# Routing queries for two heads at a time in a hybrid decoder layer with product-key experts

## The chip, the cores and the metric

The kernel runs on one core of a Trainium2 chip. The metric is device time in microseconds (us) of one execution. The engines are TensorE (PE; its weight loads are shown as PEld), VectorE (DVE), ScalarE (ACT), GpSimd (POOL) and SyncE (SP). DMA transfers run on 16 DMA engines, which all queues share: SP issues the plain loads, GpSimd the indirect gathers.

## The reference

One decoder layer on x of 512 tokens and 1024 features, float32: token mixing (four heads of gated linear attention and eight heads of stick-breaking attention, one output projection), a layer norm, then a product-key expert layer and a second layer norm. The expert layer, cut to what matters here:

```python
qry = (xt @ w_query).reshape(T, 8, 2, 128)              # w_query: 1024 x 2048
scores = einsum('thpc,hpnc->thpn', qry, sub_keys)       # two halves of 128 keys per head
s_top, i_top = top_k(scores, 16)
cand = s_top[:, :, 0, :, None] + s_top[:, :, 1, None, :]  # 16 x 16 sums
best, pos = top_k(cand.reshape(T, 8, 256), 16)
idx = chosen pair (i, j) as i * 128 + j                 # one of 16384 experts
gate = softmax(best)
out = sum over 8 heads and 16 experts of gate * gelu(expert_u[idx] . x) * expert_v[idx]
```

So each token reads 128 experts' rows, and each expert's row has 2 x 1024 floats (8 KB).

## The kernel before

**Blocks and ticks.** The 512 tokens are four blocks b of 128 tokens, one per partition. For each block, 128 gathers (one expert per token each, 1 MB: `L560`) fetch rows into a ring of 8 slots. A tick handles two of them: VectorE takes the dot product with x (`dots`, L1275), ScalarE makes gelu times gate and a scaled diagonal matrix (`weigh`, L1032 to L1042), TensorE adds the value rows through that diagonal matrix into PSUM (`values`, L809); some rows are added by VectorE in place of TensorE (`add`, L1288). Every block has 64 ticks, and tick t of it belongs to head t // 8. GpSimd issues a gather when its slot has been used up, and the first of a head's 16 when that head is `routed`.

**Order by hand.** All engines walk through one list, `PLAN`, each taking the steps it knows, so the order on each engine is written out by hand. `opening()` is the part before the ticks: the projections of block 0, its attention, and its first heads' routing. `window(b)` says in which tick of block b each other step stands: in block 0 the second pass of the projections for the other 384 tokens (`p2`, groups gg, qs, ks, vs with 8 steps each, in ticks 1 to 24), then the attention of block b+1 (`z`, `log`, `sums`, `w`, `av`, `mix`), its layer norm and `turn_x1`/`copy_x1T` in ticks 45 and 46. In a tick stand the dots, these steps, `weigh`, `values` and the adds of the tick before.

**Routing a head.** Twelve steps, `ROUTE`, one per tick, beginning 16 ticks before the head's own first tick: `query` (TensorE, 8 products with 256 columns of w_query, L778), `copy_q` (ScalarE, L1005), `query_T` (two transposes, L784), `copy_qT` (L1011), `scores` (two products, L792), `copy_scores` (VectorE, L1211), `top_1` and `top_2` (VectorE, the 16 largest of each half with their places, L1214 to L1221), `best` (sums and the 16 largest of 256, L1231), `gate_exp` (ScalarE), `pick` and `routed` (VectorE; the indices and gates). All products and copies use one PSUM bank (`ROUTE_BANK`); float32 products take two passes, so 8 products are 16 records in the trace. Heads 0 and 1 of block 0 are asked for in the opening, head 1's first eight steps there under head 0's route and between the state updates (`su`, `state`) of the linear attention.

**Weight pieces.** w_query, w_out and the w_in of the second pass come in pieces of 1 MB (L463), in the order in which the plan uses them (`PIECES`), through three buffers (`WST = 3`): SP waits until piece n has been used and then loads piece n+3:

```python
if step in ("mix", "query") or (step == "p2" and arg[1] % 4 == 3):
    n = PIECE_AT[step, (arg[0], arg[1] - 3) if step == "p2" else arg]
    if n + WST < len(PIECES):
        sp_eng.wait_ge({"mix": mixed, "query": q_done, "p2": p2_done}[step], ORD[step, arg])
        load_piece(n + WST)
```

A piece of w_query is all 1024 rows by 256 columns (rows of 1 KB in memory), one of w_in is 512 rows by 512 columns (2 KB), one of w_out 256 rows by 1024 (4 KB). A group of the second pass has two pieces, here called gg0 and gg4 and so on.

Of the kernel before, what the change touches and what calls it, by code (L numbers as in the profile page):

```python
# [8 lines left out]
ACT = mybir.ActivationFunctionType  # L9
AX_X = mybir.AxisListType.X  # L10

P = 128
D = 1024
SEQ = 512
NB = SEQ // P
KC = D // P
# [4 lines left out]
PH, NKEYS, TOPK = 8, 128, 16  # L21
# [64 lines left out]
for _n, (_b, _par, _c) in enumerate(SB_TILES):  # L86
# [12 lines left out]
AV_BANK = 6  # L99
SU_BANK = 7  # L100

ROUTE = ["query", "copy_q", "query_T", "copy_qT", "scores", "copy_scores", "top_1", "top_2", "best", "gate_exp",
         "pick", "routed"]
QUERY_LEAD = 16
X1T_AT = 45
PASS_2_AT, LINEAR_AT, TURN_AT, STICK_1_AT = 1, 1, 26, 26


def tile_steps(i):
# [3 lines left out]
def opening():  # L113

    plan = [("p", (i, q)) for q in range(PARTS) for i in range(4)] + [("ev", i) for i in range(4)]
    fill = []
    for i in range(TILE_AT["vg", 1], len(TILES)):
        fill += tile_steps(i)

    def tile(g, j):  # L120
        return tile_steps(TILE_AT[g, j])

    def take(n):
        while fill and n:
            n -= fill[0][0] == "p"
            plan.append(fill.pop(0))
            while fill and fill[0][0] != "p":
                plan.append(fill.pop(0))

    plan += tile("a", 0) + tile("vg", 0)  # L130
    plan += [("u", 0), ("decay_log", 0), ("cumulate", 0)]
    plan += tile("gg", 0)
    plan += [("decay_exp", 0), ("decayed", 0)]
    plan += tile("qs", 0)
    plan += [("kst", 0), ("copy_kst", 0)] + [(step, (0, par)) for step in ("att", "mask_att") for par in range(2)]
    ks0 = tile("ks", 0)
    plan += ks0[:2] + [("su", 0), ("state", 0), ("heads_T", "qs"), ("copy_heads_T", "qs")]
    plan += ks0[2:] + [(step, (0, par)) for step in ("gla_out", "copy_gla") for par in range(2)]
    plan += [("squares", (0, 0)), ("roots", (0, 0)), ("gate", (0, 0)),
                       ("su", 1), ("state", 1)]  # L140
    vs0 = tile("vs", 0)
    plan += vs0[:1] + [("heads_T", "ks"), ("copy_heads_T", "ks")] + vs0[1:2]
    plan += [("z", 0), ("z", 1), ("log", 0), ("sp", 0), ("log", 1), ("sp", 1)]
    plan += vs0[2:] + [("turn", (0, 0)), ("copy_oT", (0, 0))]
    take(1)
    plan += [("sums", 0), ("sums", 1), ("w", 0), ("w", 1), ("mix", (0, 0)), ("av", (0, 0)), ("av", (0, 1)),
             ("copy_sb", 0), ("squares", (0, 1)), ("roots", (0, 1)), ("gate", (0, 1)), ("mix", (0, 1))]
    take(1)
    plan += [("turn", (0, 1)), ("copy_oT", (0, 1))]
    take(1)  # L150
    plan += [("mix", (0, 2)), ("mix", (0, 3)), ("load_rest", 0), ("residual", 0), ("variance", 0), ("root", 0), ("normalise", 0)]
    take(4)
    plan += [("turn_x1", 0), ("copy_x1T", 0)]
    take(1)
    for step in ROUTE:
        plan.append((step, (0, 0)))
    take(6)
    return plan, fill

# [58 lines left out]
def window(b):  # L218

    ticks, early = [[] for _ in range(TICKS)], []  # L220
    pairs = []
    if b:
        pairs += [(1, ("ffn", b - 1)), (1, ("variance2", b - 1)), (2, ("root2", b - 1)), (3, ("normalise2", b - 1)),
                  (3, ("store", b - 1))]
    pairs.append((10 if b else 0, ("acc", b)))
    if b < NB - 1:
        if b == 0:
            more, t = linear()
            more = second_pass() + more + [(t, ("load_late", 0))]
            t = STICK_1_AT  # L230
        else:
            more, t = [(1, ("load_x", b + 1))], 2
        pairs += more
        more, t1 = stick(b + 1, t)
        last, t2 = finish(b + 1, t1)
        stretch = (X1T_AT - 2 - t) / (t2 - t)
        assert stretch >= 1 or (b == 0 and t2 <= X1T_AT), (b, t2)
        stretch = max(stretch, 1)
        pairs += [(t + int((at - t) * stretch), step) for at, step in sorted(more + last, key=lambda pair: pair[0])]
        pairs += [(X1T_AT, ("turn_x1", b + 1)), (X1T_AT + 1, ("copy_x1T", b + 1))]  # L240
    heads = [(b, h) for h in range(1, PH)] + [(b + 1, 0)] * (b < NB - 1)
    for r, head in enumerate(heads):
        for i, step in enumerate(ROUTE):
            pairs.append((8 * (r + 1) - QUERY_LEAD + i, (step, head)))
    for at, step in sorted(pairs, key=lambda pair: pair[0]):
        if at >= 0:
            assert at < TICKS
            ticks[at].append(step)
        else:
            early.append((TICKS + at, step))  # L250
    return ticks, early


def make_plan():
# [8 lines left out]
    states = [(step, c) for c in range(2, 7) for step in ("su", "state")]  # L263
    for _, step in wins[0][1]:
        plan.append(step)
        if step[0] in ("copy_q", "copy_qT"):
            left_over(plan, 2)
            plan += states[:2]
            states = states[2:]
    while states:  # L270
        left_over(plan, 2)
        plan += states[:2]
# [27 lines left out]
def hybrid_layer(nc, x, xT, w_in, w_gate, b_gate, gains, w_out, ln, w_query, keysT, experts, out):  # L300
    ctx = ExitStack()
    with ctx:
# [84 lines left out]
        def wT(n):  # L387
            return sp[2 + n] if n < 2 else wT_late[n % W_BUFS]

        q_sb = rt[:, 0:256]  # L390
        qT_sb = rt[:, 256:512].rearrange("p (s t) -> p s t", s=2)
        sc = rt[:, 512:768].rearrange("p (s n) -> p s n", s=2)
        sc2 = rt[:, 768:1024].rearrange("p (s n) -> p s n", s=2)
        cand = rt[:, 1024:1280]
        cand2 = rt[:, 512:768]
        onehot = rt[:, 768:1280].rearrange("p (s k a) -> p s k a", s=2, k=TOPK)
        gates = small[:, 0:256]
        top = small[:, 256:288].rearrange("p (s k) -> p s k", s=2)
        topf = small[:, 288:320].rearrange("p (s k) -> p s k", s=2)
# [41 lines left out]
        def _(sp_eng):  # L441
# [8 lines left out]
                sp_eng.dma_start(w_buf[g], w_v[:, :, COLS[g]:COLS[g] + 512]).then_inc(w_in_sem[g], 16)  # L450

            def load_piece(i):
                step, (b, j) = PIECES[i]
                if step == "mix":
                    src = wo_v[:, 2 * j:2 * j + 2, :]
                    dst = piece[i % WST].rearrange("p (k n) -> p k n", k=2)
# [1 line left out]
                    src = w_v[:, j:j + 4, COLS[b]:COLS[b] + 512]  # L458
                    dst = piece[i % WST].rearrange("p (k n) -> p k n", k=4)
                else:  # L460
                    src = wq_v[:, :, j * QW:(j + 1) * QW]
                    dst = piece[i % WST].rearrange("p (k n) -> p k n", k=KC)
                sp_eng.dma_start(dst, src).then_inc(piece_in[i % WST], 16)  # L463

            def load_ln(dst, first, done):
# [98 lines left out]
        def _(pe):  # L564
# [199 lines left out]
                                     x_sb[b % 2][:, k * P:(k + 1) * P], ident[:])  # L764
                mm.then_inc(x1T_done, 1)

            def query(b, h):
                n = PIECE_AT["query", (b, h)]
                if h == 0:
                    pe.wait_ge(x1T_copied, b + 1)  # L770
                    if b == 0:
                        pe.wait_ge(mix_used, 1)
                if n >= 0 and (b or h):
                    pe.wait_ge(sc_copied, b * PH + h)
                pe.wait_ge(piece_in[n % WST], 16 * (n // WST + 1))
                wq = piece[n % WST].rearrange("p (k n) -> p k n", k=KC)
                for k in range(KC):
                    mm = t.matmul(bank[ROUTE_BANK][:, 0:QW], x1T[:, k, :], wq[:, k, :], start=k == 0, stop=k == KC - 1)  # L778
                mm.then_inc(q_done, 1)

            def query_T(b, h):
                pe.wait_ge(q_copied, b * PH + h + 1)
                for s in range(2):
                    mm = t.transpose(bank[ROUTE_BANK][:, s * P:(s + 1) * P], q_sb[:, s * P:(s + 1) * P], ident[:])  # L784
                mm.then_inc(qT_done, 1)

            def scores(b, h):
                pe.wait_ge(qT_copied, b * PH + h + 1)
                if (b, h) == (0, 0):
                    pe.wait_ge(keys_in, 16)  # L790
                for s in range(2):
                    mm = t.matmul(bank[ROUTE_BANK][:, s * P:(s + 1) * P], qT_sb[:, s, :],  # L792
                                  keys[:, h * QW + s * P:h * QW + (s + 1) * P], start=True, stop=True)
                mm.then_inc(sc_done, 1)

            def values(g):
# [56 lines left out]
        def _(act):  # L853
# [144 lines left out]
                                       bank[X1T_BANKS[b][i]][:].rearrange("p (k n) -> p k n", k=4), ACT.Copy)  # L998
                ins.then_inc(x1T_copied, 1)

            def copy_q(b, h):
                act.wait_ge(q_done, b * PH + h + 1)
                if b or h:
                    act.wait_ge(qT_done, b * PH + h)
                a.activation(q_sb, bank[ROUTE_BANK][:, 0:QW], ACT.Copy).then_inc(q_copied, 1)  # L1005

            def copy_qT(b, h):
                act.wait_ge(qT_done, b * PH + h + 1)
                if b or h:
                    act.wait_ge(sc_done, b * PH + h)  # L1010
                a.activation(qT_sb, bank[ROUTE_BANK][:, 0:QW].rearrange("p (s n) -> p s n", s=2),  # L1011
                             ACT.Copy).then_inc(qT_copied, 1)

            def gate_exp(b, h):
                act.wait_ge(best_ready, b * PH + h + 1)
# [71 lines left out]
        def _(dve):  # L1087
# [117 lines left out]
                v.scalar_tensor_tensor(out=y, in0=y, scalar=value[:], in1=ln_sb[:, 1, :],  # L1205
                                       op0=ALU.mult, op1=ALU.add).then_inc(done, 1)

            def copy_scores(b, h):
                dve.wait_ge(sc_done, b * PH + h + 1)
                st.wait()  # L1210
                v.tensor_copy(sc, bank[ROUTE_BANK][:, 0:QW].rearrange("p (s n) -> p s n", s=2)).then_inc(sc_copied, 1)  # L1211

            def top16(src, src2, vals, where):
                st(v.max(vals[:, 0:8], src))  # L1214
# [6 lines left out]
                st(v.max_index(where[:, 8:16], vals[:, 8:16], src2))  # L1221

            def top_half(b, h, s):
                dve.wait_ge(sc_copied, b * PH + h + 1)
                top16(sc[:, s, :], sc2[:, s, :], top[:, s, :], topi[:, s, :])

            def candidates(b, h):
                st.wait()
# [156 lines left out]
```

## Time and profile before

| | us |
|---|---|
| time before, median of 3 runs (1607.73 to 1612.12) | 1611.06 |
| the profiled execution's own time | 1610.13 |
| its span in the trace | 1608.2 |
| TensorE busy | 1332.6 (83%) |
| VectorE busy | 1093.8 (68%) |
| ScalarE busy | 662.8 (41%) |
| DMA, mean over the span | 386 GB/s |

A busy share is an average over stages with different limits. A DMA share near 1 in a stretch says that the 16 engines had work all the time in it; it can read a little over 1, as packets overlap. Gathers stand on queue q0, SP's loads on q1.

### The profile page before, as it was taken

The page shows a single profiled execution, that of the slowest core. Times are in us where ns is not written, and L with a number is a line of the kernel's source. Part 1 is how long each engine was busy: PE and PEld are TensorE (multiplying, and loading weights), DVE is VectorE, ACT ScalarE, POOL GpSimd, SP SyncE. Part 2 cuts the span into 40 slices and gives each one's busy share as a digit, 9 for nine tenths or more (in the row PEclk, how much of TensorE's full clock was granted, in tenths as well). Part 3 has the DMA queues.
Part 4 walks back from the last instruction along what each step waited for, and adds up shares of the span by engine and source line. Part 5 has one row for each costly group of instructions (what it writes and reads, how often), then busy time and mean ns, then how long its engine had stood idle before and what let it go on. Part 6 is the DMA issues. An engine that isn't in the chain of part 4 may idle for free.

```text
span 1608.2 us, 12639 instructions
## 1 busy us (share of the span) xinstructions
PE 1332.6 (83%) x3672; PEld 649.3 (40%) x3672; DVE 1093.8 (68%) x2439; ACT 662.8 (41%) x1692; POOL 609.2 (38%) x529
## 2 busy tenths in 40 slices
PE   8998998988767799887777898897767888788775
PEld 3445455444333345443333444443333333333332
DVE  0226888777877767766767777776777766677754
ACT  0342333394333567532433585543433433333322
POOL 0002433444344344434344334443444434344431
PEclk9999999999888999999899899999898999999999
DMA  8456999999999999999999999999999999999994
GB/s 278 176 171 242 410 409 400 383 420 414 408 413 415 415 421 412 419 416 409 398 415 412 401 410 364 395 415 412 408 416 416 400 418 417 417 422 420 421 410 205
DMA packets 128309, 620.11 MB, mean 386 GB/s; under 512 B 11872, under 2 KB 45680, under 8 KB 62576
## 3 DMA queue, kind: packets, MB, share of 16 engines
q0 software_dynamic: 73728, 536.90, 81.2%
q1 hardware_dynamic: 54512, 82.41, 14.5%
q8 instruction: 29, 0.48, 0.1%
q14 instruction: 40, 0.33, 0.1%
HBM read 617.17 MB, written 2.10 MB: 385 GB/s over the span
## 4 chain that ended last, share of the span: by engine, by line
PE 41%; DMA 38%; ACT 10%; DVE 6%; issue 3%; POOL 2%; SPq 0%; POOLq 0%; DVEq 0%; ACTq 0%
DMA ring<-in_experts_dram,idx 38%; PE bank L809 22%; PE bank L778 3%; DVE ring L1275 3%; PE bank L585 3%; PE bank L614 3%; PE bank L616 2%; ACT L1032 2%; PE bank L582 2%; ACT small L1036 2%; POOL ring L560 2%; ACT diag L1042 1%; PE bank L752 1%; ACT L927 1%; PE bank L661 1%
## 5 line engine op out<-in xcount | busy, mean ns | idle before, releaser
L809 PE MATMUL bank<-ring,diag 128*128 128x512 f32 x1732 | 864.6, 644 | 248.5 <-ACT diag L1042 240.1
L560 POOL DMA_INDIRECT ring<-in_experts_dram,idx x512 | 606.3, 1184 | 968.8 <-PE bank L809 688.4
L809 PEld LDWEIGHTS bank<-ring,diag 128*128 128x128 f32 x1732 | 338.3, 204 | 693.8 <-issue 344.1
L1275 DVE CUSTOM_DVE_ANT_0 ring<-ring,linear_sb 128x1024 f32<-128x1024 f32 x256 | 311.5, 1223 | 201.6 <-DMA ring<-in_experts_dram,idx 201.0
L1275 DVE CUSTOM_DVE_ANT_0 ring<-ring,x_first 128x1024 f32<-128x1024 f32 x256 | 310.1, 1222 | 144.9 <-DMA ring<-in_experts_dram,idx 144.2
L1032 ACT ACTIVATE small<-small 128x2 f32<-128x2 f32 x256 | 51.8, 202 | 611.7 <-DVE small L1275 610.6
L1042 ACT ACTIVATE diag<-ident,small 128x128 f32<-128x128 f32 x433 | 154.5, 395 | 8.4
L1036 ACT ACTIVATE small<-small 128x1 f32<-128x1 f32 x512 | 122.8, 287 | 8.4
L778 PE MATMUL bank<-wst,x1T 128*128 128x256 f32 x512 | 117.8, 384 | 0.0
L778 PEld LDWEIGHTS bank<-wst,x1T 128*128 128x128 f32 x512 | 98.2, 193 | 26.7 <-issue 14.2
L1288 DVE SCALAR_TENSOR_TENSOR acc<-ring,small,acc 128x1024 f32<-128x1024 f32 x79 | 100.9, 1277 | 7.5 <-ACT small L1036 4.2
L1032 ACT ACT_TABLE_LOAD x71 | 91.1, 1283 | 1.3
L585 PE MATMUL bank<-ring 128*128 128x512 f32 x112 | 50.2, 595 | 0.0
L1275 DVE DVE_READ_ACCUMULATOR2_ANT small<- 128x1 f32 x512 | 42.1, 82 | 0.0
L1095 DVE TENSOR_SCALAR ln<-bank,bg 128x512 f32<-128x512 f32 x2 | 1.4, 746 | 53.6 <-ACT acc L897 53.6
L1016 ACT ACT_TABLE_LOAD x28 | 35.9, 1283 | 0.5
L582 PE MATMUL bank<-ring,wst 128*128 128x512 f32 x64 | 30.2, 636 | 6.6 <-DMA wst<-in_w_in_dram 6.6
L1219 DVE MAX8 small<-rt 128x8 f32<-128x128 f32 (+1 forms) x96 | 32.6, 339 | 3.3
L1214 DVE MAX8 small<-rt 128x8 f32<-128x128 f32 (+1 forms) x96 | 32.2, 335 | 1.2
L1005 ACT ACTIVATE rt<-bank 128x256 f32<-128x256 f32 x32 | 12.2, 380 | 48.7 <-PE bank L778 48.2
L927 ACT ACT_TABLE_LOAD x20 | 25.7, 1283 | 14.2 <-PE bank L664 11.1
L1217 DVE MATCH_REPLACE8 rt<-small,rt 128x128 f32<-128x128 f32 (+1 forms) x96 | 30.7, 320 | 0.0
(172 smaller groups left out, 1042.0 us busy)
## 6 DMA issues: line engine op xcount, KB each, us to landing
wst<-in_w_query_dram SPq DMA_DIRECT2D x32, 1024.0 KB, 25.0
wst<-in_w_out_dram SPq DMA_DIRECT2D x16, 1024.0 KB, 11.3
ring<-in_w_in_dram SPq DMA_DIRECT2D x4, 2048.0 KB, 10.4
wst<-in_w_in_dram SPq DMA_DIRECT2D x8, 1024.0 KB, 14.9
ring<-in_experts_dram,idx POOLq DMA_INDIRECT x512, 12.8
ring<-in_xT_dram SPq DMA_DIRECT2D x4, 512.0 KB, 7.0
wst<-in_w_in_dram SPq DMA_DIRECT2D x4, 512.0 KB, 7.8
wst<-in_w_in_dram SPq DMA_DIRECT2D x1, 2048.0 KB, 9.1
```

The source lines that it names most:

```text
L560: g.indirect_dma_start(rows[s], None, experts, bass.IndirectOffsetOnAxis(ap=idx[:, col:col + 1], axis=0)).then_inc(landed[s], 16)
L582: mm = t.matmul(bk[:], w_buf[g][:, k, j * P:(j + 1) * P], xT_sb[:, k, :], start=k == 0, stop=k == KC - 1)
L585: mm = t.matmul(bk[:], xT_sb[:, k, j * P:(j + 1) * P], w_buf[g][:, k, :], start=k == 0, stop=k == KC - 1)
L614: mm = t.matmul(bk[:], xT_rest[k][:, j * P:(j + 1) * P], w, start=k == 0, stop=k == KC - 1)
L778: mm = t.matmul(bank[ROUTE_BANK][:, 0:QW], x1T[:, k, :], wq[:, k, :], start=k == 0, stop=k == KC - 1)
L809: mm = t.matmul(bank[n][:], diag[:, s, :], rows[s][:, D + n * 512:D + (n + 1) * 512], start=VALS[m] == (VALS[b * SLOTS - 1] if b else 0) + ...
L927: act.preload_act_table_set("natural_log_exp_and_others")
L1032: st(a.activation(acts[:, s0:s0 + GROUP], dots[:, s0:s0 + GROUP], ACT.Gelu))
L1036: ins = a.activation(wts[:, s:s + 1], acts[:, s:s + 1], ACT.Copy, scale=gates[:, col:col + 1])
L1042: a.activation(diag[:, s, :], ident[:], ACT.Copy, scale=wts[:, s:s + 1]).then_inc(diag_done, 1)
L1275: ins = v.tensor_tensor_reduce(u, u, x_sb[b % 2], 1.0, 0.0, ALU.mult, ALU.add, dots[:, s:s + 1])
L1288: v.scalar_tensor_tensor(out=acc[:], in0=rows[s][:, D:2 * D], scalar=wts[:, s:s + 1], in1=acc[:], op0=ALU.mult, op1=ALU.add).then_inc(add_ ...
```

## The change

Queries are made for two heads at a time (a pair p: heads 2p and 2p+1). A piece of w_query holds 512 columns and 512 of the 1024 rows, so a query step comes as two halves with four products of 512 columns each. `copy_q`, `query_T`, `copy_qT`, `scores` and `copy_scores` serve both heads (four transposes and four score products), the rest of the route stays by head. The tables of ticks change with it: halves at t and t+1, copy and transposes at t+3, second copy and scores at t+4, score copy at t+5; `pick` and `routed` stand one tick earlier than before. In block 0 the opening asks for pair 0 and routes head 0; head 1's choice stands in ticks 0 to 2, and pair 1 in ticks 0 to 5. The state updates and left-over projections follow head 0's route with nothing between them. The query copy lies where the scores lay, so it waits for the route of all earlier heads.

```diff
-ROUTE = ["query", "copy_q", "query_T", "copy_qT", "scores", "copy_scores", "top_1", "top_2", "best", "gate_exp",
-         "pick", "routed"]
+ASK = [("query", 0), ("query", 1), ("copy_q", 3), ("query_T", 3), ("copy_qT", 4), ("scores", 4), ("copy_scores", 5)]
+CHOOSE = [("top_1", 6), ("top_2", 7), ("best", 8), ("gate_exp", 9), ("pick", 9), ("routed", 10)]
+def ask(b, p, t):
+    return [(t + at, (step, (b, p, at) if step == "query" else (b, p))) for step, at in ASK]
+def choose(b, h, t):
+    return [(t + at, (step, (b, h))) for step, at in CHOOSE]
...
-    for step in ROUTE:
-        plan.append((step, (0, 0)))
+    plan += [step for _, step in ask(0, 0, 0) + choose(0, 0, 0)]
...
-    heads = [(b, h) for h in range(1, PH)] + [(b + 1, 0)] * (b < NB - 1)
-    for r, head in enumerate(heads):
-        for i, step in enumerate(ROUTE):
-            pairs.append((8 * (r + 1) - QUERY_LEAD + i, (step, head)))
+    if b == 0:
+        pairs += [(i // 2, step) for i, (_, step) in enumerate(choose(0, 1, 0))]
+    else:
+        pairs += choose(b, 1, 8 - QUERY_LEAD)
+    for p in range(1, PH // 2):
+        t = 16 * p - QUERY_LEAD
+        pairs += ask(b, p, t) + choose(b, 2 * p, t) + choose(b, 2 * p + 1, t + 8)
+    if b < NB - 1:
+        t = 8 * PH - QUERY_LEAD
+        pairs += ask(b + 1, 0, t) + choose(b + 1, 0, t)
...
-        if step[0] in ("copy_q", "copy_qT"):
-            left_over(plan, 2)
-            plan += states[:2]
-            states = states[2:]
...
-        q_sb = rt[:, 0:256]
-        sc = rt[:, 512:768].rearrange("p (s n) -> p s n", s=2)
+        q_sb = rt[:, 0:512]
+        sc = rt[:, 0:512].rearrange("p (h s n) -> p h s n", h=2, s=2)
...
-                    src = wq_v[:, :, j * QW:(j + 1) * QW]
-                    dst = piece[i % WST].rearrange("p (k n) -> p k n", k=KC)
+                    half = 4 * PIECES[i][1][2]
+                    src = wq_v[:, half:half + 4, j * 2 * QW:(j + 1) * 2 * QW]
+                    dst = piece[i % WST].rearrange("p (k n) -> p k n", k=4)
...
-                for k in range(KC):
-                    mm = t.matmul(bank[ROUTE_BANK][:, 0:QW], x1T[:, k, :], wq[:, k, :], start=k == 0, stop=k == KC - 1)
+                for k in range(4):
+                    mm = t.matmul(bank[ROUTE_BANK][:], x1T[:, 4 * half + k, :], wq[:, k, :],
+                                  start=half == 0 and k == 0, stop=half == 1 and k == 3, skip_group_check=True)
...
-                if b or h:
-                    act.wait_ge(qT_done, b * PH + h)
-                a.activation(q_sb, bank[ROUTE_BANK][:, 0:QW], ACT.Copy).then_inc(q_copied, 1)
+                if b or p:
+                    act.wait_ge(routed, b * PH + 2 * p)
+                a.activation(q_sb, bank[ROUTE_BANK][:], ACT.Copy).then_inc(q_copied, 1)
```

## Rows read from the trace of the kernel before

**Rows 1.** The page: GB/s in 40 slices of 40.2 us; the gathers' queue.

```profile
GB/s 278 176 171 242 410 409 400 383 420 414 408 413 415 415 421 412 419 416 409 398 415 412 401 410 364 395 415 412 408 416 416 400 418 417 417 422 420 421 410 205
...
q0 software_dynamic: 73728, 536.90, 81.2%
```

**Rows 2.** Windows: length, engines' busy us (records), TensorE's clock, DMA share, GB/s.

```profile
160.00:200.00 40.00, 38.88 (x120) 18.44 (x119) 33.29 (x66) 15.36 (x39) 16.63 (x14) 1.00 1.02 411
...
290.00:295.00 5.00, 5.00 (x13) 2.28 (x12) 4.90 (x13) 1.08 (x4) 2.04 (x2) 1.00 0.66 224
...
995.00:1000.00 5.00, 5.00 (x20) 3.63 (x20) 4.86 (x11) 0.00 (x0) 3.42 (x2) 1.00 0.55 179
```

**Rows 3.** Timeline of the opening: start us, length us, engine, line, operation.

```profile
125.43 3.62 PE L778 MATMUL bank<-wst,x1T 128*128 128x256 f32 x16
...
130.98 7.03 PE L585 MATMUL bank<-ring 128*128 128x512 f32 x16
...
131.18 0.42 DVE L1211 COPY rt<-bank 128x256 f32<-128x256 f32 x1 [8.46 <-PE bank L792]
...
134.92 0.43 DVE L1231 TENSOR_TENSOR rt<-small 128x256 f32<-128x256 f32 x1
...
141.57 1.09 POOL L560 DMA_INDIRECT ring<-in_experts_dram,idx  x1 [137.78 <-DVEq L1267]
...
152.12 1.22 DVE L1275 CUSTOM_DVE_ANT_0 ring<-ring,x_first 128x1024 f32<-128x1024 f32 x1
```

**Rows 4.** Groups by line and form: busy us, mean ns of one, idle before.

```profile
L1005 ACT ACTIVATE rt<-bank 128x256 f32<-128x256 f32 x32 | 12.2, 380 | 48.7 <-PE bank L778 48.2
...
L871 ACT ACTIVATE linear_sb<-bank 128x512 f32<-128x512 f32 x4 | 2.3, 587 | 7.1 <-PE bank L585 7.1
...
L1095 DVE TENSOR_SCALAR ln<-bank,bg 128x512 f32<-128x512 f32 x2 | 1.4, 746 | 53.6 <-ACT acc L897 53.6
```

**Rows 5.** Timeline of SP's queue: when pieces are asked for.

```profile
253.01 0.37 SPq L463 DMA_DIRECT2D wst<-in_w_in_dram  x1
261.60 0.37 SPq L463 DMA_DIRECT2D wst<-in_w_query_dram  x1
274.34 0.37 SPq L463 DMA_DIRECT2D wst<-in_w_in_dram  x1
```

**Rows 6.** DMA issues of 261, 274 and 412 to 440 us; last, us to landing.

```profile
wst<-in_w_query_dram SPq DMA_DIRECT2D x1, 1024.0 KB, 13.7
...
wst<-in_w_in_dram SPq DMA_DIRECT2D x1, 1024.0 KB, 15.3
...
wst<-in_w_query_dram SPq DMA_DIRECT2D x1, 1024.0 KB, 53.2
```

**Rows 7.** DMA queues in 1400:1500, 1100:1280, 145:175, 178:225: packets, MB, share.

```profile
q0 software_dynamic: 5774, 42.04, 101.1%
...
q1 hardware_dynamic: 6969, 7.02, 11.6%
...
q1 hardware_dynamic: 717, 1.40, 12.2%
...
DMA packets 4546, 19.33 MB, mean 411 GB/s; under 512 B 288, under 2 KB 1312, under 8 KB 2650
...
q1 hardware_dynamic: 2410, 3.79, 22.2%
```

**Rows 8.** Timeline of TensorE in block 0: values of tick 1; ticks 20 and 24.

```profile
164.37 1.98 PE L809 MATMUL bank<-ring,diag 128*128 128x512 f32 x4
...
283.35 6.00 PE L614 MATMUL bank<-wst,ogT 128*128 128x512 f32 x12
...
311.95 3.62 PE L778 MATMUL bank<-wst,x1T 128*128 128x256 f32 x16
315.40 1.88 PE L809 MATMUL bank<-ring,diag 128*128 128x512 f32 x4
```

More of the change, by code:

```diff
@@ L388, in wT @@
             return sp[2 + n] if n < 2 else wT_late[n % W_BUFS]
-        q_sb = rt[:, 0:256]
-        qT_sb = rt[:, 256:512].rearrange("p (s t) -> p s t", s=2)
-        sc = rt[:, 512:768].rearrange("p (s n) -> p s n", s=2)
[L393 to L396, printed above, removed]
+        q_sb = rt[:, 0:512]
+        qT_sb = rt[:, 512:1024]
+        sc = rt[:, 0:512].rearrange("p (h s n) -> p h s n", h=2, s=2)
+        sc2 = rt[:, 512:768].rearrange("p (s n) -> p s n", s=2)
+        cand = rt[:, 768:1024]
+        cand2 = rt[:, 1024:1280]
+        onehot = rt[:, 512:1024].rearrange("p (s k a) -> p s k a", s=2, k=TOPK)
         gates = small[:, 0:256]
@@ L452, in load_piece @@
             def load_piece(i):
-                step, (b, j) = PIECES[i]
+                step, (b, j) = PIECES[i][0], PIECES[i][1][:2]
                 if step == "mix":
@@ L765, in turn_x1, with query @@
                 mm.then_inc(x1T_done, 1)
-            def query(b, h):
-                n = PIECE_AT["query", (b, h)]
-                if h == 0:
+            def query(b, p, half):
+                n = PIECE_AT["query", (b, p, half)]
+                if p == 0 and half == 0:
                     pe.wait_ge(x1T_copied, b + 1)
@@ L772, in query, with query_T, scores @@
                         pe.wait_ge(mix_used, 1)
-                if n >= 0 and (b or h):
-                    pe.wait_ge(sc_copied, b * PH + h)
+                if half == 0 and (b or p):
+                    pe.wait_ge(sc_copied, ORD["copy_scores", (b, p)] - 1)
                 pe.wait_ge(piece_in[n % WST], 16 * (n // WST + 1))
-                wq = piece[n % WST].rearrange("p (k n) -> p k n", k=KC)
-                for k in range(KC):
-                    mm = t.matmul(bank[ROUTE_BANK][:, 0:QW], x1T[:, k, :], wq[:, k, :], start=k == 0, stop=k == KC - 1)
+                wq = piece[n % WST].rearrange("p (k n) -> p k n", k=4)
+                for k in range(4):
+                    mm = t.matmul(bank[ROUTE_BANK][:], x1T[:, 4 * half + k, :], wq[:, k, :],
+                                  start=half == 0 and k == 0, stop=half == 1 and k == 3, skip_group_check=True)
                 mm.then_inc(q_done, 1)
-            def query_T(b, h):
-                pe.wait_ge(q_copied, b * PH + h + 1)
-                for s in range(2):
+            def query_T(b, p):
+                pe.wait_ge(q_copied, ORD["copy_q", (b, p)])
+                for s in range(4):
                     mm = t.transpose(bank[ROUTE_BANK][:, s * P:(s + 1) * P], q_sb[:, s * P:(s + 1) * P], ident[:])
                 mm.then_inc(qT_done, 1)
-            def scores(b, h):
-                pe.wait_ge(qT_copied, b * PH + h + 1)
-                if (b, h) == (0, 0):
+            def scores(b, p):
+                pe.wait_ge(qT_copied, ORD["copy_qT", (b, p)])
+                if (b, p) == (0, 0):
                     pe.wait_ge(keys_in, 16)
-                for s in range(2):
-                    mm = t.matmul(bank[ROUTE_BANK][:, s * P:(s + 1) * P], qT_sb[:, s, :],
-                                  keys[:, h * QW + s * P:h * QW + (s + 1) * P], start=True, stop=True)
+                for s in range(4):
+                    mm = t.matmul(bank[ROUTE_BANK][:, s * P:(s + 1) * P], qT_sb[:, s * P:(s + 1) * P],
+                                  keys[:, p * 2 * QW + s * P:p * 2 * QW + (s + 1) * P], start=True, stop=True)
                 mm.then_inc(sc_done, 1)
@@ L999, in copy_x1T, with copy_q, copy_qT @@
                 ins.then_inc(x1T_copied, 1)
-            def copy_q(b, h):
-                act.wait_ge(q_done, b * PH + h + 1)
-                if b or h:
-                    act.wait_ge(qT_done, b * PH + h)
-                a.activation(q_sb, bank[ROUTE_BANK][:, 0:QW], ACT.Copy).then_inc(q_copied, 1)
[L1007 to L1012, printed above, removed]
+            def copy_q(b, p):
+                act.wait_ge(q_done, ORD["query", (b, p, 1)])
+                if b or p:
+                    act.wait_ge(routed, b * PH + 2 * p)
+                a.activation(q_sb, bank[ROUTE_BANK][:], ACT.Copy).then_inc(q_copied, 1)
+            def copy_qT(b, p):
+                act.wait_ge(qT_done, ORD["query_T", (b, p)])
+                a.activation(qT_sb, bank[ROUTE_BANK][:], ACT.Copy).then_inc(qT_copied, 1)
             def gate_exp(b, h):
@@ L1206, in normalise, with copy_scores @@
                                        op0=ALU.mult, op1=ALU.add).then_inc(done, 1)
-            def copy_scores(b, h):
-                dve.wait_ge(sc_done, b * PH + h + 1)
+            def copy_scores(b, p):
+                dve.wait_ge(sc_done, ORD["scores", (b, p)])
                 st.wait()
-                v.tensor_copy(sc, bank[ROUTE_BANK][:, 0:QW].rearrange("p (s n) -> p s n", s=2)).then_inc(sc_copied, 1)
+                v.tensor_copy(rt[:, 0:512], bank[ROUTE_BANK][:]).then_inc(sc_copied, 1)
             def top16(src, src2, vals, where):
@@ L1223, in top_half @@
             def top_half(b, h, s):
-                dve.wait_ge(sc_copied, b * PH + h + 1)
-                top16(sc[:, s, :], sc2[:, s, :], top[:, s, :], topi[:, s, :])
+                dve.wait_ge(sc_copied, ORD["copy_scores", (b, h // 2)])
+                top16(sc[:, h % 2, s, :], sc2[:, s, :], top[:, s, :], topi[:, s, :])
             def candidates(b, h):
```

## The prediction

> **What bounds the kernel now.** I read the page first: after about 144 us the core moves some 410 GB/s until the end, with thinner slices only near 300 and 1000 us, and the gathers of expert rows hold four fifths of the DMA engines' time [rows 1]. The windows say the same: a share of 1.02 is what a full stretch reads, and the two deepest gaps are where the ring of eight row buffers had run empty (0.66 at 290 us, 0.55 at 995 us) [rows 2]. So from the first gather on, the kernel costs the DMA time of its bytes plus the time in which no gather is outstanding. Busy shares of the engines say little here.
>
> There is one stretch with a second bound. Between 151 and 317 us (ticks 0 to 24 of block 0, in which the second projection pass runs) the timeline of TensorE shows matmuls back to back, and the ring runs empty at 290 us because TensorE frees slots too late [rows 2, 8]. There what TensorE does, and what it waits for, counts as much as bytes.
>
> **The opening (later first gather).** Now the first query takes 16 passes of 256 columns, 3.62 us; the pair takes 16 passes of 512 columns, which a projection of that shape does in 7.03 us [rows 3]: +3.4. The steps behind it run one after the other until the score copy starts at 131.18 us, 2.1 us after the query's end [rows 3]. Their wider forms: two ScalarE copies at 0.59 where the narrow one took 0.38 (+0.4), the VectorE copy of 512 columns out of PSUM at most 0.75 instead of 0.42 (+0.3) [rows 4], and of the other 1.35 us, which hold two transposes, two score products and the hand-overs, I take half again, as the work doubles and the hand-overs don't (+0.7). Sum +4.8 us for the first gather, which stood at 141.57 (bounds: 3.4 if the small steps hide, 3.4 + 2.1 + 0.4 = 5.9 if all of them double). The second half piece of w_query is asked for when the third mixing product's predecessor is done, near 111 us, and pieces landed in some 5 us there, so it is in time. That is a delay of the DMA's start: +4.8.
>
> What is moved out of the opening is head 1's query (3.62 us) and its route. TensorE had it under VectorE's route of head 0, at no cost; now the second pair's two halves stand in ticks 0 and 1, behind the state updates. The first dots stood at 152.12 us behind those updates. The updates start 4.8 later, but have no longer head 1's score copy and two top-16 between them (3.7 us of VectorE, as head 0's took from 131.18 to 134.92) [rows 3], so dots start 1 to 2 later, and the values of tick 0 too. In tick 1 the two steps of the second pass and the attention product stand as before, and a half query of 3.5 us behind them, ahead of the values: these, at 164.37 us before [rows 8], come 1.8 + 3.5 = 5.3 or a little more later, and those of ticks 2 to 6 5.5 to 7 (transposes and scores of a pair among them), against a DMA that is 4.8 later. Gathers are asked for so much later, and I take +2 for thin spots (0 to 3). From tick 8 on, where the old head 3 query is gone, TensorE is 2.5 us late only.
>
> **The weight pieces (a new wait).** Pieces of w_query, w_in and w_out go through three buffers in plan order, and SP loads piece n+3 when piece n has been used. Counted through the plan, before: ks0 is piece 12, ks4 13, head 4's query 14, vs0 15, vs4 16, head 5's 17. After: pieces 4 and 5 are pair 0, 6 the first half of pair 1, 7 gg0, 8 the second half, 9 gg4, 10 qs0, 11 qs4, 12 ks0, 13 ks4, 14 and 15 the halves of pair 2 (ticks 16, 17), 16 vs0, 17 vs4, 18 and 19 pair 3. So vs0, needed in tick 20, was loaded after ks0's last use (tick 15, 253.01 us, 30 us ahead of its use at 283.35); now it is loaded after ks4's last use (tick 18). That is the point at which vs4 was asked for, 274.34 us [rows 5, 8]. Shifted by 2.5 and by the second half query now in front of it (3.5, with small steps about 0.7), it is asked for at 281. SP has by then issued two others: vs4 after the first half (264) and pair 3's first piece after the second (276). Alone a piece landed in 15.3 us; the third of a run asked for close together took 53.2 [rows 6]. Pieces of 2 KB rows take 12 to 15 us each beside gathers, one after the other: vs4 until 282, pair 3's until 292, vs0 last. The gathers run out meanwhile (all eight slots are asked for by 287), and all that is queued has landed at about 301. TensorE reaches vs0 at 286 or 287 and waits 14 us. Nothing but that one load is late, but behind it in TensorE's order stand the values of ticks 20 and on, which free the slots that GpSimd waits for.
>
> Price: TensorE resumes at 301, does vs0 and vs1 (5.2) and values of tick 20 (1.9), so the DMA is dry from about 302 to 310, 8 us, and slightly thin until tick 24 (1.5), as 30.4 us of TensorE then feed 10 gathers. Before, ticks 20 to 24 took 283.35 to 317.3, with head 5's query of 3.62 at 311.95 in them [rows 8]. The dry spell of before (1.02 − 0.66 of 5 us is 1.8 in that one window [rows 2], some 3 with its edges) goes into the new one. Net +6.5; bounds −1.5 (vs0 on time, the old spell half gone) and +12 (it lands at 306). In the other blocks the pieces that could be late are the second half of pair 3 in block 2, loaded three ticks ahead (16 us against 15), and mixing pieces; TensorE has idle time there, and I add +1 for it and for half queries in ticks 1 and 17, where the gap at 995 us lies [rows 2] (0 to +4). ScalarE no longer waits for a query it has just been queued behind (48.2 us of waits ahead of the query copy [rows 4]); almost all of that lay beside full DMA, so I count nothing (the cover is the ring's in-flight gathers; where it was gone it may give back 1 or 2). The new wait of the query copy for the previous head's route lies one tick behind that route, with ScalarE's weighing between: nothing.
>
> **The bytes.** 1 MB pieces of w_query come now in rows of 1 KB, afterwards of 2 KB. In 1100 to 1280 us, where SP's queue carries only w_query, 7.02 MB held 11.6% of 180 us: 2.97 us per MB, 3.12 a piece. In 145 to 175 us it carries w_in in 2 KB rows: 12.2% of 30 us for 1.40 MB, 2.61 per MB, 2.74 a piece [rows 7]. Gathers of 8 KB rows cost 101.1% of 100 us for 42.04 MB, 2.40. The three rise with the inverse of the row's length, so I believe them. By 0.38 a piece and 29 pieces that load in saturated time: −11.0. From 178 to 225 us SP's queue takes 22.2% of 47 us for 3.79 MB; 1024 of its packets have 1 KB (the packets counted under 2 KB less those under 512 B, which belong to the gathers), 1.05 MB at 2.97, so 2.68 is left per MB of 2 KB rows, and 0.31 a piece (−9), which is the near end; the far one is that rows of 2 KB cost what the gathers' do, 0.6 a piece (−17). I take the middle row, as it holds nothing but 2 KB rows and gathers [rows 7].
>
> The Trainium skill (DMA: Bandwidth & Descriptors, Specifications) puts the smallest transfer for line rate at 512 B; by it 1 KB and 2 KB rows would cost alike and the term would be nothing. The rows of the windows above speak against that.
>
> The other savings are off the path: TensorE 16 times 0.2 us (7.24 against 7.03 a pair), copies of VectorE and ScalarE some 0.1 to 0.2 a pair.
>
> **Sum.** 4.8 + 2 + 6.5 + 1 − 11.0 = +3.3 on the profiled execution's 1610.1, 1613.4. That execution lies 0.9 under the median of the runs, so 1614 against 1611.1. About 0.3%, 4.8 us, is what a measurement of this kernel can tell from no change.
>
> **Rivals.**
> 1. *vs0 arrives on time* (faster). The piece asked for at 261.60 us, while another was in flight, landed in 13.7 us [rows 6], since the gathers were thin. If vs0 lands by 290, TensorE waits at most 3 us, the term is −1.5, the thin spots 1: 4.8 + 1 − 1.5 − 11 = −6.7, 1604. Against it: it is issued third in a queue. It decides if vs0 lands less than about 5 us after TensorE asks.
> 2. *The wait is wider* (slower): vs0 lands at 306 with the gathers' share unshrunk, +12, thin spots 3, other blocks 3, bytes −9: +13.8, with fewer of them +9, 1620 to 1624. For it: 53.2 us in the rows, and the dry spells at 295 and 995 us, which show that the ring has little cover in just these ticks. It passes 0.3% already if the wait costs 2 us more than I take.
> 3. *Row length is worth nothing*, as beside a fixed rate of bytes: then 4.8 + 2 + 6.5 + 1 = +14, 1625. The rows of 1 KB and 2 KB differ by 0.3 to 0.5 us a piece by either reckoning, so this is unlikely. The Trainium skill's page (DMA: Bandwidth & Descriptors, Specifications) would have it so from 512 B up.
>
> **Chances.** Forecast (within the band around +3.3) 0.42; rival 1 0.20; rival 2 0.33; rival 3 0.05. So faster 0.20, same 0.42, slower 0.38. The likeliest one's own range is 1609 to 1616; the range that holds 8 in 10 reaches from rival 1 to rival 2, 1603 to 1624.
>
> **What would show it.** The first gather near 146.4 us; a wait of TensorE for a w_in piece of 8 to 17 us just ahead of vs0 (about 287 us), with a window of 5 us there whose DMA share is under 0.3; values of tick 24 at about 331 instead of 315 to 317; in windows with only w_query on SP's queue 2.6 to 2.7 us of DMA per MB and 415 to 418 GB/s instead of 411; landing of w_query pieces near 15 us instead of 25. I am wrong if vs0 lands in time, if the gaps at ticks 3 to 6 (185 to 200 us) exceed 3 us, or if new dry spells open in blocks 1 to 3 near ticks 1, 17 and 33.

## The result and the profile after

The changed kernel takes 1616.78 us (median of 5 runs, 1612.78 to 1618.84), the one before 1611.06 (5 runs). The ratio is 1.0037, with a 95% interval of 1.0021 to 1.0053: slower by 6 us, a third of a per cent. The profiled execution took 1618.38 us against 1610.13, so the traces have to account for 8.25.

The page of the changed kernel: its span, GB/s in 40 slices, and the two DMA queues (packets, MB, share of the span).

```profile
span 1616.4 us, 12000 instructions
...
GB/s 285 175 172 208 413 409 386 296 409 376 415 418 418 419 421 406 420 418 416 391 418 421 419 421 388 369 420 415 399 419 420 409 416 419 421 421 417 422 421 218
...
q0 software_dynamic: 73728, 536.90, 80.7%
q1 hardware_dynamic: 38128, 82.41, 13.7%
```

The second queue before:

```profile
q1 hardware_dynamic: 54512, 82.41, 14.5%
```

Beside [rows 1], slices 8 (296 instead of 383) and 10 (376 instead of 414) are thinner, and most full slices read 415 to 421 instead of 408 to 416. Both halves of the story stand in these rows: SP's queue moves the same bytes in fewer and longer packets, and there are new gaps in block 0.

The opening in the timeline (start, length; L790 is the query, L1221 the score copy, L572 the gather), to be read against [rows 3]:

```profile
124.88 7.03 PE L790 MATMUL bank<-wst,x1T 128*128 128x512 f32 x16
...
135.13 0.69 DVE L1221 COPY rt<-bank 128x512 f32<-128x512 f32 x1 [12.96 <-PE bank L805]
...
145.79 1.09 POOL L572 DMA_INDIRECT ring<-in_experts_dram,idx  x1 [142.01 <-DVEq L1277]
```

From the first query's start to the first gather it is 20.91 us, before 141.57 − 125.43 = 16.14: 4.8 us more. In this execution the query itself began 0.55 us earlier than in the one before (124.88 against 125.43), so on the clock of the two traces the first gather is 4.2 us later (145.79 against 141.57).

SP's queue around the second pass of block 0, to be read against [rows 5]; and from the same queue, the time to landing (last) of the pieces asked for at 276.38 and 280.67 us:

```profile
264.50 0.37 SPq L475 DMA_DIRECT2D wst<-in_w_in_dram  x1
276.38 0.37 SPq L475 DMA_DIRECT2D wst<-in_w_query_dram  x1
280.67 0.37 SPq L475 DMA_DIRECT2D wst<-in_w_in_dram  x1
```

```profile
wst<-in_w_query_dram SPq DMA_DIRECT2D x1, 1024.0 KB, 4.9
...
wst<-in_w_in_dram SPq DMA_DIRECT2D x1, 1024.0 KB, 14.6
```

The last one is vs0. It landed at 295.3 us, and TensorE (L626 is the second pass, L822 the values) had to wait for it, as its timeline shows against [rows 8]:

```profile
287.07 3.46 PE L822 MATMUL bank<-ring,diag 128*128 128x512 f32 x4 [1.80 <-ACT diag L1052]
295.42 8.20 PE L626 MATMUL bank<-wst,ogT 128*128 128x512 f32 x12 [4.89 <-DMA wst<-in_w_in_dram]
303.46 1.05 PE L805 MATMUL bank<-keys,rt 128*128 128x128 f32 x8
304.35 1.88 PE L822 MATMUL bank<-ring,diag 128*128 128x512 f32 x4
...
326.67 1.88 PE L822 MATMUL bank<-ring,diag 128*128 128x512 f32 x4
```

It waits 4.89 us, and then the twelve passes of vs0 and vs1 take 8.20 us, which took 6.00 before and 5.31 at full clock: the clock granted was 0.50 of full speed, the lower level of 1.2 GHz, from 295 to 301 us, behind a wait in which TensorE did nothing. Values of tick 20 come at 304.35 and those of tick 24 at 326.67 instead of 315.40.

The windows of 5 us (last two columns: DMA share, GB/s; the one before: TensorE's clock), to be read against [rows 2]:

```profile
275.00:280.00 5.00, 5.00 (x15) 2.53 (x14) 3.39 (x5) 0.00 (x0) 1.36 (x2) 1.00 0.63 225
...
295.00:300.00 5.00, 4.58 (x6) 2.03 (x7) 0.00 (x0) 0.00 (x0) 0.00 (x0) 0.50 0.84 347
300.00:305.00 5.00, 5.00 (x18) 2.72 (x17) 0.45 (x1) 0.00 (x0) 0.00 (x0) 0.89 0.00 0
305.00:310.00 5.00, 5.00 (x13) 2.16 (x12) 4.90 (x13) 1.08 (x4) 2.31 (x2) 1.00 0.16 33
...
365.00:370.00 5.00, 5.00 (x12) 2.16 (x11) 4.91 (x11) 2.87 (x4) 1.73 (x2) 0.91 0.76 269
...
790.00:795.00 5.00, 5.00 (x13) 2.22 (x12) 4.83 (x11) 1.09 (x4) 3.28 (x4) 1.00 0.76 269
...
1005.00:1010.00 5.00, 5.00 (x9) 2.07 (x9) 4.86 (x12) 2.71 (x7) 2.15 (x2) 0.74 0.56 190
```

For a measure of dry time I sum, over all windows of 5 us from 150 to 1575 us whose share is under 0.985, what is missing to 1. VectorE's and GpSimd's columns, empty or nearly so beside a share of 0.00, show that everything waits for TensorE there.

| dry time, us | 150 to 345 | 345 to 960 | 960 to 1060 | to 1575 | all |
|---|---|---|---|---|---|
| before | 2.1 | 1.1 | 3.7 | 0.5 | 7.3 |
| changed | 12.1 | 4.5 | 4.3 | 0.6 | 21.4 |

So 4.2 us of later start in these two traces and 14.1 us of new dry time stand against what the longer rows of w_query give back. That must be 4.2 + 14.1 − 8.25 = 10.1 us, if the account is complete; the experiments measure it by itself. The account is not good to a tenth: for the run with the half query a tick earlier, below, the same working (later start plus dry time) misses the profiled time by 2.4 us.

### The profile page after: what moved, and what is told of

Its sections match the earlier page's. It is cut to its first block, busy times and chain, and to the rows that moved or that the text cites. A ratio compares the mean times of both kernels' runs of the same rounds, so it can differ in the third digit from the quotient of the medians.

```text
span 1616.4 us, 12000 instructions
## 1 busy us (share of the span) xinstructions
PE 1333.4 (82%) x3416; PEld 597.8 (37%) x3416; DVE 1089.8 (67%) x2423; ACT 658.2 (41%) x1660; POOL 607.0 (38%) x529
## 3 DMA queue, kind: packets, MB, share of 16 engines
q1 hardware_dynamic: 38128, 82.41, 13.7%
## 4 chain that ended last, share of the span: by engine, by line
PE 39%; DMA 38%; DVE 9%; ACT 8%; issue 4%; POOL 2%; SPq 0%; DVEq 0%; POOLq 0%; ACTq 0%
DMA ring<-in_experts_dram,idx 37%; PE bank L822 19%; PE bank L790 4%; DVE ring L1285 4%; PE bank L626 3%; PE bank L597 3%; PE bank L628 2%; PE bank L594 2%; POOL ring L572 2%; ACT small L1046 1%; ACT L1042 1%; DMA wst<-in_w_in_dram 1%; ACT diag L1052 1%; PE bank L764 1%; ACT L940 1%
## 5 line engine op out<-in xcount | busy, mean ns | idle before, releaser
L822 PE MATMUL bank<-ring,diag 128*128 128x512 f32 x1732 | 859.5, 642 | 248.1 <-ACT diag L1052 238.2
L572 POOL DMA_INDIRECT ring<-in_experts_dram,idx x512 | 604.1, 1180 | 979.2 <-PE bank L822 692.4
L822 PEld LDWEIGHTS bank<-ring,diag 128*128 128x128 f32 x1732 | 337.6, 203 | 722.8 <-issue 360.6
L790 PE MATMUL bank<-wst,x1T 128*128 128x512 f32 x256 | 118.0, 605 | 0.2 <-DMA wst<-in_w_query_dram 0.2
L790 PEld LDWEIGHTS bank<-wst,x1T 128*128 128x128 f32 x256 | 49.0, 194 | 60.8 <-issue 59.8
L1221 DVE COPY rt<-bank 128x512 f32<-128x512 f32 x16 | 11.0, 687 | 28.2 <-PE bank L805 28.2
## 6 DMA issues: line engine op xcount, KB each, us to landing
wst<-in_w_query_dram SPq DMA_DIRECT2D x32, 1024.0 KB, 16.1
wst<-in_w_out_dram SPq DMA_DIRECT2D x16, 1024.0 KB, 11.7
ring<-in_w_in_dram SPq DMA_DIRECT2D x4, 2048.0 KB, 10.6
```

The lines of the kernel that those rows point to most:

```text
L572: g.indirect_dma_start(rows[s], None, experts, bass.IndirectOffsetOnAxis(ap=idx[:, col:col + 1], axis=0)).then_inc(landed[s], 16)
L790: mm = t.matmul(bank[ROUTE_BANK][:], x1T[:, 4 * half + k, :], wq[:, k, :], start=half == 0 and k == 0, stop=half == 1 and k == 3, skip_gro ...
L822: mm = t.matmul(bank[n][:], diag[:, s, :], rows[s][:, D + n * 512:D + (n + 1) * 512], start=VALS[m] == (VALS[b * SLOTS - 1] if b else 0) + ...
```

## Experiments

Ratios are to the kernel before, run on the same chip. Differences between kernels are taken from their ratios (1% is 16.1 us); the interval of each ratio is 1.9 to 3.5 us to either side. Dry time is that of one profiled execution of each kernel.

**One half query a tick earlier.** Here ks4's piece comes between the two halves, and vs0's piece is asked for after the first half.

```diff
-        pairs += ask(b, p, t) + choose(b, 2 * p, t) + choose(b, 2 * p + 1, t + 8)
+        asked = ask(b, p, t)
+        if (b, p) == (0, 2):
+            asked[0] = (t - 1, asked[0][1])
+        pairs += asked + choose(b, 2 * p, t) + choose(b, 2 * p + 1, t + 8)
```

> The changed kernel with one step moved: in block 0 the first half query of pair 2 stands in tick 15 instead of 16, so that its piece comes ahead of ks4's and vs0's piece is asked for after it (near 262 us) and not after ks4's last use (280.67 us). Theory (late piece): TensorE finds vs0 on time near 290 us, its clock doesn't fall there, the dry spell of 300 to 309 us shrinks from 10 us to 1 to 3; time 6 to 9 us under the changed kernel, 1608 to 1611, and the second half's piece, asked for at 255, must land by 272. Rival (the wider queries and the later start are what costs, the wait for the piece is a consequence): the time stays within 2 us of 1616.8 and the dry spell is found elsewhere before 330 us.

Measured: 1606.5 us, ratio 0.9972 (0.9960 to 0.9983). Against the changed kernel's 1.0037 that is 10.5 us less, somewhat more than expected, and under the kernel before. TensorE finds vs0's piece there (no DMA wait from 255 to 335 us), and its timeline runs on:

```profile
287.97 3.54 PE L825 MATMUL bank<-ring,diag 128*128 128x512 f32 x4 [1.80 <-ACT diag L1055]
291.30 5.49 PE L629 MATMUL bank<-wst,ogT 128*128 128x512 f32 x12
296.64 1.05 PE L808 MATMUL bank<-keys,rt 128*128 128x128 f32 x8
297.53 1.88 PE L825 MATMUL bank<-ring,diag 128*128 128x512 f32 x4
...
319.85 1.88 PE L825 MATMUL bank<-ring,diag 128*128 128x512 f32 x4
```

```profile
275.00:280.00 5.00, 5.00 (x14) 2.41 (x13) 4.93 (x9) 0.08 (x1) 0.77 (x1) 1.00 0.72 271
...
295.00:300.00 5.00, 5.00 (x19) 2.72 (x18) 2.27 (x3) 0.00 (x0) 0.00 (x0) 1.00 0.97 392
300.00:305.00 5.00, 5.00 (x13) 2.27 (x12) 4.90 (x14) 1.08 (x4) 3.33 (x3) 1.00 0.59 197
```

The clock falls here too, behind the waits for ScalarE (0.50 from 289 to 291 us), but it is back before the passes of vs0 and vs1, which take 5.49 us and not 8.20. The values of ticks 20 and 24 come 6.8 us earlier, and the dry time falls from 12.1 to 3.9 us up to 345 us and from 21.4 to 11.2 in all, by 10.2. The gap at 275 us stays: it is not the late piece. Of the 10.5 us, some 8 are the stall and its spell; the rest is less dry time behind it and noise.

**The same pieces in rows of 1 KB.** w_query lies otherwise in memory; plan, products and bytes are those of the changed kernel.

```diff
...
-                    src = wq_v[:, half:half + 4, j * 2 * QW:(j + 1) * 2 * QW]
+                    src = wq_v[:, 2 * half:2 * half + 8, j * QW:(j + 1) * QW]
...
-        "w_query": i["peer_w_query"][0],
+        "w_query": i["peer_w_query"][0].reshape(8, 128, 4, 2, 256).transpose(0, 3, 1, 2, 4).reshape(2048, 1024),
```

> The changed kernel with w_query laid out so that the same pieces are read in rows of 1 KB, as before the change, and nothing else. Theory (bytes count, 0.31 to 0.38 us a piece, 29 pieces): 9 to 11 us above the changed kernel, 1626 to 1628, and 2.9 to 3.0 us of DMA per MB on SP's queue. Rival (row length is worth nothing): within 2 us of 1616.8. Second rival (pieces that land later, 25 us instead of 15, bring new waits of TensorE): more than 14 us above.

Measured: 1626.24 us, ratio 1.0103 (1.0081 to 1.0124), 10.6 us above the changed kernel (some 6 to 15 by the two intervals); its dry time is 20.8 us against 21.4, about the same, so this is bytes and not waits. In the two traces the same difference is 8.7 us (7.8 of time, 0.6 of dry time and 0.3 of an earlier start). SP's queue from 425 to 550 us, first of this kernel, then of the changed one:

```profile
q1 hardware_dynamic: 4940, 4.98, 11.8%
```

```profile
q1 hardware_dynamic: 2311, 4.57, 9.7%
```

That is 2.96 against 2.65 us of DMA per MB.

**The kernel before with rows of 2 KB.**

```diff
...
-                    src = wq_v[:, :, j * QW:(j + 1) * QW]
-                    dst = piece[i % WST].rearrange("p (k n) -> p k n", k=KC)
+                    src = wq_v[:, j]
+                    dst = piece[i % WST].rearrange("p (k n) -> p k n", k=4)
...
+        "w_query": i["peer_w_query"][0].reshape(4, 2, 128, 8, 256).transpose(3, 0, 2, 1, 4).reshape(4096, 512),
```

> The kernel before with w_query laid out so that its pieces are read in rows of 2 KB, plan and queries as before. Theory (bytes): 9 to 11 us under the kernel before, 1600 to 1602. Rival (nothing): 1611. If this and the run with 1 KB rows agree in size, the rest of the change costs 15 to 17 us.

Measured: 1602.81 us, ratio 0.9952 (0.9934 to 0.9969): 7.7 us less, 5 to 10.6 by the interval. Its dry time is 10.9 us instead of 7.3, so 3.6 us of what the shorter transfers save went into new gaps. By the traces the bytes alone gave 10.5 us (8.4 of time, 3.6 of gaps, less 1.5 of an earlier start).

**The kernel before with the first query's products done twice.**

```diff
-                for k in range(KC):
-                    mm = t.matmul(bank[ROUTE_BANK][:, 0:QW], ...)
+                for _ in range(2 if (b, h) == (0, 0) else 1):
+                    for k in range(KC):
+                        mm = t.matmul(bank[ROUTE_BANK][:, 0:QW], ...)
```

> The kernel before with the products of the very first query done twice, so that the first gather comes 3.6 us later and nothing else is moved. Theory (a later start of the DMA counts in full, but the dry spell at 290 us gives some back): +1.5 to +3.6, 1612.5 to 1614.7. Rival (TensorE's own work to tick 24 decides and hides the later start): within 1 us of the kernel before.

Measured: 1613.33 us, ratio 1.0021 (1.0008 to 1.0033), 3.4 us more (1.3 to 5.3). The first gather is issued at 143.66 us, in an execution whose opening ran 1.35 us ahead up to that query (the transposes before it at 121.43 instead of 122.78), so it is 3.4 later. The dry time (7.6 against 7.3) gave nothing back. So a later start of the DMA is not hidden; that it counts in full fits the interval, which is wide.

**The kernel before with vs0's piece asked for late.** This is nearly the converse of the first experiment: one more wait on SP's queue, with no step of the plan moved. The wait also holds back the two loads behind it on that queue.

```diff
                         sp_eng.wait_ge({"mix": mixed, "query": q_done, "p2": p2_done}[step], ORD[step, arg])
+                        if PIECES[n + WST] == ("p2", ("vs", 0)):
+                            sp_eng.wait_ge(p2_done, ORD["p2", ("ks", 7)])
```

> The kernel before with one more wait on SP's queue: vs0's piece is asked for only after ks4's last use, as in the changed kernel (near 274 us instead of 253), and the pieces behind it in the queue with it. Queries and rows as before. Theory (that one late piece costs some 10 us in the changed kernel): TensorE reaches vs0 at 283 and waits until 290 to 293, the DMA is dry for 7 to 10 us instead of 2; +6 to +10 us, 1617 to 1621. Rival (the wait needs the wide queries of ticks 16 and 17 beside it): under +3 us.

Measured: 1621.4 us, ratio 1.0062 (1.0050 to 1.0074), 10 us more, the upper end of what was expected. The piece is asked for at 277.35 us, head 5's at 277.76 instead of 261.60, vs4's from 278.34 on instead of at 274.34. TensorE's rows for head 4's query and for vs0, and four windows, read:

```profile
259.24 5.29 PE L780 MATMUL bank<-wst,x1T 128*128 128x256 f32 x16 [2.32 <-DMA wst<-in_w_query_dram]
...
293.95 8.41 PE L616 MATMUL bank<-wst,ogT 128*128 128x512 f32 x12 [7.07 <-DMA wst<-in_w_in_dram]
```

```profile
260.00:265.00 5.00, 5.00 (x18) 3.98 (x17) 2.98 (x8) 0.42 (x2) 0.00 (x0) 0.75 0.52 215
265.00:270.00 5.00, 5.00 (x16) 2.71 (x15) 2.99 (x4) 2.33 (x5) 2.28 (x2) 1.00 0.38 113
...
300.00:305.00 5.00, 5.00 (x16) 2.54 (x15) 2.16 (x3) 0.00 (x0) 0.00 (x0) 1.00 0.28 102
305.00:310.00 5.00, 5.00 (x13) 2.16 (x12) 4.90 (x14) 1.09 (x4) 2.96 (x3) 1.00 0.59 208
```

The wait for vs0's piece, the half clock behind it and the dry spell from 300 us on come here without a wide query anywhere, so they do not need the half queries of ticks 16 and 17. The 10 us are not the price of that wait alone, though. Dry time grew by 12.7 us in this trace (20.0 against 7.3), and only some 4 of it lie in the spell behind the wait (5.9 from 300 to 315 us, against 1.9 at 290 to 300 before). Another 8.2 us lie between 260 and 280 us, ahead of it. There SP's queue was empty, as the two loads that ran in this stretch before (vs0's and head 5's, 2.74 and 3.12 us of DMA) had been put off, and head 4's piece, asked for at 233.06 us (234.06 before), took 26.0 us to land instead of 22.7, so that TensorE waited 2.32 us and did the query at half clock. That the total is 10 us in both experiments is in part a coincidence.

**Rows of 8 KB, on both plans.** Each piece is one row per partition; the first on the paired queries with the half early, the second on the plan before.

```diff
...
+        "w_query": i["peer_w_query"][0].reshape(2, 4, 128, 4, 512).transpose(3, 0, 2, 1, 4).reshape(1024, 2048),
...
+        "w_query": i["peer_w_query"][0].reshape(8, 128, 8, 256).transpose(2, 1, 0, 3).reshape(1024, 2048),
```

> The changed kernel with the first half of pair 2 in tick 15 and w_query laid out so that each piece is one row of 8 KB per partition. Theory (bytes; the gathers' 8 KB rows cost 2.40 us per MB, rows of 2 KB 2.61 to 2.65): another 6 to 7 us under the kernel with the half early, 1599 to 1601. Rival (packets of two queues take turns, and longer ones of SP's queue hold back the gathers, so nothing is won beyond 2 KB): 1605 to 1607.

> The kernel before with w_query in rows of 8 KB per partition and piece, plan and queries as before. Theory (bytes): 5 to 7 us under the one with 2 KB rows, 1596 to 1598, and the fastest of all, 3 us under the paired queries with the half early, as the opening is 4.8 us shorter. Rival: 1602, as with 2 KB.

Measured: 1602.34 us, ratio 0.9943 (0.9931 to 0.9956), and 1598.04 us, ratio 0.9920 (0.9908 to 0.9933). The longer rows give 4.7 and 5.2 us more than those of 2 KB, a little less than expected; the cost on SP's queue is 2.49 us per MB (6.44 MB in 8.9% of 180 us of the second, from 1100 to 1280 us, below). The plan before keeps 3.7 us of lead over the paired one, and it is the fastest kernel of the study, 13 us under the kernel before. The rival of nothing won beyond 2 KB is out in both.

```profile
q1 hardware_dynamic: 901, 6.44, 8.9%
```

## Why the prediction was right in part

The sign of the sum, the place of the new wait, the later start and the saved bytes held, and 1616.8 lies in the range. The likeliest case, 1609 to 1616, was just missed: with 6 us the change passed the 0.3% that the forecast had kept it under (its interval, 0.21% to 0.53%, has 0.3% in it), and what came lies between it and the second rival. That the total is only 3 us off owes something to luck, as steps 4 and 5 show.

1. **The opening, +4.8.** 4.8 from the query to the first gather, and doubling the first query showed that such a delay is not hidden (3.4 us, 1.3 to 5.3).
2. **Thin spots in ticks 3 to 6, +2.** There were none. Values of tick 1 came at 169.87 instead of 164.37, 5.5 later as reckoned, but the windows from 180 to 205 us all read 1.01 or more. The ring held more cover there than I gave it.
3. **The piece order.** vs0's piece was expected to be asked for at 281 and was at 280.67; vs4's at 264 (264.50), pair 3's at 276 (276.38). The count of pieces through the plan was what found this.
4. **"vs0 last" in a queue, landing at 301, a wait of 14 us.** This step failed. The pieces ahead were all but in when vs0's was asked for (landed at 277.0 and 281.3 us): vs4's took 12.5 us, pair 3's only 4.9, as the gathers had gone dry. vs0's landed after 14.6 us, at 295.3. TensorE also came later than the 287 I had, at 290.5. The timeline before is not back to back there, as I had read it; TensorE idles 4.28 us for ScalarE just ahead of vs0:

```profile
280.52 3.03 PE L809 MATMUL bank<-ring,diag 128*128 128x512 f32 x4 [4.28 <-ACT diag L1042]
```

At 286 or 287 TensorE would have come if this idle time had taken up the second half query. It took up nothing: ScalarE's chain of copies, table loads and weighing starts only when a step of the second pass is done on TensorE (at 280.68 instead of 274.34 us), so it moved with TensorE, and 4.05 us of waits for it remained (2.25 and 1.80). So the wait for the piece was 4.9. The rows of a thin stretch, 13.7 us for a piece behind another [rows 6], were the better guide than the 53.2 of a full one.
5. **Price of it, +6.5.** This term was too small: in dry time up to 345 us it was +10.0. The wait was a third of what I expected and yet the cost was larger, for two reasons that the prediction left out. TensorE's clock was at half by the end of the wait, which made the passes 3 us longer (8.20 against 5.31). And there was a new gap of 1.8 us at 275 us: by the timeline the second half query of tick 17 stood ahead of the values there, and GpSimd sat idle for 9.5 us; no run takes that half away. The end of the dry spell came out nearly as forecast, as two errors cancelled: the piece landed 6 us earlier than I had it, and the slow passes and what stood behind them used most of that up. GpSimd's next gather was issued at 307.0 us, and the forecast has it near 308. The spell's start, 299 us and not 302, made it longer. Taking the late piece away gave 10.5 us; putting it into the kernel before cost 10, but not by the wait alone.
6. **Other blocks, +1.** Dry time after 345 us grew from 5.2 to 9.4: +4. Most of it lies before 960 us, right after the stall (365 to 385 us) and near 635 and 790; the gap around 1000 us was there before (3.7 against 4.3). The part after the stall shrank with the late piece gone. The shorter transfers bring somewhat more of it than the plan, as the four kernels show that have either plan with either row: 5.2 (before, 1 KB), 7.9 (before, 2 KB), 7.2 (changed, 1 KB), 9.4 (changed, 2 KB). So rows of 2 KB add 2.2 to 2.7 us of gaps and the plan 1.5 to 2.0, in one trace of each. The terms of bytes and gaps are not independent, then: part of what the shorter transfers save comes back as gaps.
7. **The bytes, −11.0.** 10.6 in the changed kernel, 7.7 in the one before. The price per MB from one window of w_in pieces, 2.61, was 2.65 in the changed one. The third rival is out. The Trainium skill (DMA: Bandwidth & Descriptors, Specifications) puts the smallest transfer for line rate at 512 B. Read as the length from which rows cost alike, that does not hold here: 2.96, 2.65 and 2.49 us per MB at 1, 2 and 8 KB.

With the terms of the traces: 4.2 + 14.1 for start and dry time, less 8.7 to 10.5 for the bytes, makes 7.8 to 9.6, against 8.25 of the profiled executions. The errors of steps 2, 5 and 6 (−2, +3.5 and +3) make up the difference to the +3.3 that was forecast, within the 2 us to which such an account closes. ScalarE's waits for the query went down from 48.2 to 11.7 us, and the sum needs no term for it, as reckoned; the query copy never waited for the route.

## What to carry to other kernels

Where pieces go through a few buffers in the order of a plan, merging two uses into a block of two moves the loads of what comes behind: write the list of pieces with its numbers for both plans, and look for the piece whose predecessor by n−3 is now used just before it. A row read in a bulk transfer beside a saturated DMA is worth lengthening by itself (13 us here, by laying the weights out otherwise), without touching the plan. And where DMA is the bound, add up dry time and not waits: a wait of 4.9 us cost some 8 us of dry time, as the clock fell behind it and the ring of gathers ran empty.

## What the runs showed of the hardware that was not expected

The time in which a piece lands beside saturated gathers goes with its number of rows (in the profile, packets): on the plan before, the median over 32 pieces of w_query was 25.0 us with rows of 1 KB, 16.2 with 2 KB and 9.2 with 8 KB, and on the changed one 25.8, 16.1 and, with the half early, 9.1, while the DMA time of the piece only fell from 3.1 to 2.6 us. So a queue with short rows beside one with 8 KB rows gets a small part of the bytes: 1.05 MB in 25.0 us are 42 GB/s of some 410. The Trainium skill (DMA: Bandwidth & Descriptors, Queues, rings and completion order) says that each engine takes turns between its queues packet by packet. The order of the three medians agrees; no run here shows how many rows make a turn. Longer rows bring a piece in earlier as well, which a late piece could use; no run here tries that on vs0's.
